# A whole-layer kernel: expert outputs stored by block and gathered by token at the end, a zero fill of their buffer, and an earlier place for the last modulation weights

**Profiler page.** The page is one execution under the profiler, slowest core; times in us unless marked ns, Lnnn a source line. Parts: engine busy times, 40 slices in busy tenths (PEclk is TensorE's granted clock), DMA queues, the critical chain, the costliest instruction groups (busy, mean ns, idle before and its releaser), DMA issues. The chain is left out here.

```text
span 1304.4 us, 16842 instructions
## 1 busy us (share of the span) xinstructions
PE 1125.7 (86%) x7213; PEld 583.3 (45%) x7213; DVE 388.4 (30%) x644; ACT 219.2 (17%) x443; POOL 162.6 (12%) x211
## 2 busy tenths in 40 slices
PE   6999999999998897989899993988988878887771
PEld 5543344644555555979645451333323333333330
DVE  3244427233005444345522335111111101111105
ACT  4011213221003552424200120000000000000002
POOL 2100001050102443223100000010000000000000
PEclk7899999799996997989899995989989998888995
DMA  9512534325605000000082536999999999999975
GB/s 363 201 65 96 200 114 169 129 85 184 183 26 136 1 1 26 4 2 4 19 311 96 219 124 263 400 428 427 427 427 427 429 426 427 428 427 427 427 297 204
DMA packets 56757, 295.17 MB, mean 226 GB/s; under 512 B 8755, under 2 KB 15253, under 8 KB 43113
## 3 DMA queue, kind: packets, MB, share of 16 engines
q1 hardware_dynamic: 48362, 278.02, 53.3%
q0 software_dynamic: 6016, 11.87, 2.5%
q10 hardware_dynamic: 2304, 4.20, 0.8%
HBM read 284.61 MB, written 16.79 MB: 231 GB/s over the span
## 5 line engine op out<-in xcount | busy, mean ns | idle before, releaser
L2368 PE MATMUL ps<-ring,zrT 128*64 128x512 f32 x704 | 169.4, 638 | 33.3 <-issue 30.4
L894 PE MATMUL ps<-ring,uT 128*128 128x512 f32 x384 | 168.6, 596 | 0.6 <-PE ps L825 0.6
L2388 PE MATMUL ps<-ring,hdT 128*64 128x512 f32 x352 | 122.4, 632 | 6.0 <-issue 4.0
L2368 PEld LDWEIGHTS ps<-ring,zrT 128*64 128x64 f32 x704 | 58.1, 146 | 135.6 <-issue 135.1
L885 PE MATMUL ps<-uT,ring 128*128 128x512 f32 x256 | 115.1, 608 | 2.0 <-DVE uT L619 1.4
L894 PEld LDWEIGHTS ps<-ring,uT 128*128 128x128 f32 x384 | 72.1, 191 | 91.5 <-issue 91.5
L2171 DVE TENSOR_TENSOR zrT<-zrT,ps 128x512 f32<-128x512 f32 x16 | 11.0, 687 | 289.0 <-PE ps L2368 289.0
L2368 PE MATMUL ps<-mg,zrT 128*64 128x512 f32 x160 | 73.2, 612 | 7.4 <-issue 7.4
L885 PEld LDWEIGHTS ps<-uT,ring 128*128 128x128 f32 x256 | 49.0, 194 | 67.4 <-issue 66.4
L1977 ACT ACTIVATE zrT<-ps 128x512 f32<-128x512 f32 x16 | 9.6, 597 | 412.6 <-PE ps L2368 412.6
L1902 POOL DMA_INDIRECT y_dram<-zrT,y_at x16 | 16.3, 1017 | 437.1 <-DVE zrT L2180 437.1
(11 more groups left out here) (383 smaller groups left out, 1478.0 us busy)
## 6 DMA issues: line engine op xcount, KB each, us to landing
ring<-in_moe_w_gate_dram SPq DMA_DIRECT2D x22, 2048.0 KB, 30.0
ring<-in_moe_w_up_dram SPq DMA_DIRECT2D x22, 2048.0 KB, 33.6
ring<-in_moe_w_down_dram SPq DMA_DIRECT2D x22, 2048.0 KB, 32.7
ring<-in_w_in_dram SPq DMA_DIRECT2D x8, 2048.0 KB, 13.9
ring<-in_w_ada_dram SPq DMA_DIRECT2D x8, 2048.0 KB, 9.2
mod<-in_moe_w_up_dram SPq DMA_DIRECT2D x5, 2048.0 KB
mg<-in_moe_w_up_dram SPq DMA_DIRECT2D x5, 2048.0 KB, 30.8
uT<-in_moe_w_down_dram SPq DMA_DIRECT2D x5, 2048.0 KB, 36.0
```

The source lines that it names most:

```text
L894: ins = pe.matmul(ps[:, n % 4, :], uT[:, k, P * i:P * i + P], w, start=(k == 0), stop=(k == KD - 1))
L2368: ins = pe.matmul(ps[HALF * r:HALF * r + HALF, "gu".index(kind), :], xgT[:, b % 2, k, HALF * r:HALF * r + HALF], w[r][:, k, :], start=(k = ...
L2388: ins = pe.matmul(ps[HALF * r:HALF * r + HALF, 2 + c, :], hdT[:, j, HALF * r:HALF * r + HALF], w[r][:, j, 512 * c:512 * c + 512], start=(j ...
```

**Starting point.**

- time, median of 3: 1306.52 us (1306.26 to 1309.21)
- time of the profiled execution: 1306.26 us
- its span: 1304.4 us
- TensorE busy: 1125.7 us (86%)
- VectorE busy: 388.4 us (30%)
- ScalarE busy: 219.2 us (17%)
- GpSimd busy: 162.6 us (12%)
- DMA: 295.17 MB, of them 16.79 MB written to HBM

**Task.**

```python
# T = 512 tokens, D = 1024, one layer; all float32
mod = silu(c) @ w_ada + b_ada                       # 6 x 1024 modulation values, sh1 sc1 gt1 sh2 sc2 gt2
u = rmsnorm(h, norm_mix_g) * (1 + sc1) + sh1
z = u @ w_in                                        # rwkv columns, attention columns, 2 x 1024 gate columns
merged = gates[0] * (rwkv7(zr) @ p_rwkv) + gates[1] * (nsa(zn) @ p_nsa)
h = h + gt1 * (merged @ w_out)
u2 = rmsnorm(h, norm_ffn_g) * (1 + sc2) + sh2
h = h + gt2 * hier_moe(u2, ...)                     # 32 experts, 2 per token
out = rmsnorm(h, norm_final_g)

# hier_moe: the 2T (token, expert) entries are sorted by expert and cut into blocks
def expert_block(xblk, e):
    return (silu(xblk @ w_gate[e]) * (xblk @ w_up[e])) @ w_down[e]
y = segment_sum(yb * buf_w[:, None], buf_tok)       # the two weighted results of each token are added
```

**Patch.** It has three parts.

1. Expert outputs. A block is now stored to its own 128 rows of `y_dram` (row = 128 x block + place); a column of `y_at` is the block's rows, pushed out of bounds where the place is empty. The table of entries and its eight matmuls go; in their place VectorE keeps `row_y`, the row of each token's two results. At the end GpSimd, in place of SyncE, fetches the eight 128-row tiles with indirect DMAs over `row_y`.
2. `y_dram` grows from 1024 to 3968 rows of 4 KB (16.25 MB) and is filled with zeros once, by one DMA that GpSimd issues in the first stage after its product for c = 0, from the zeroed tile `vrep`.
3. The modulation units 9, 10 and 11 are loaded one after another ahead of all four merge-gate units. VectorE sums each unit from 4 on one tile earlier, the last two at the first tile of gate logits, and TensorE and ScalarE follow two tiles after it.

```diff
--- before.py
+++ after.py
@@ -89,7 +89,7 @@
     parts["place"] = i[:, None]
     parts["steps"] = np.broadcast_to(HALF * np.arange(1, T // HALF), (P, T // HALF - 1))
     parts["tile_down"] = np.broadcast_to(NT - np.tile(np.arange(NT), 2), (P, 2 * NT))
-    parts["entry_down"] = np.broadcast_to(2 * NT - np.arange(2 * NT), (P, 2 * NT))
+    parts["y_row"] = i[:, None] + P * np.arange(NPAIR)[None, :]
 
     late = lambda k: 2 if k == "headspread" else 1 if k.startswith("lvl") else 0
     at, cols, n, common = {}, [], 0, 0
@@ -128,12 +128,11 @@
     win_unit("kcvc", NSA0 + 512, 256)
     ada_unit(8)
     win_unit("kv", NSA0 + 768, 512)
-    ada_unit(9)
-    for n in range(4):
-        j, b = n // 2, n % 2
-        win_unit(f"zg{b}{j}", GATE0 + D * b + 512 * j, 512)
-        if n < 2:
-            ada_unit(10 + n)
+    for u in (9, 10, 11):
+        ada_unit(u)
+    for j in range(2):
+        for b in range(2):
+            win_unit(f"zg{b}{j}", GATE0 + D * b + 512 * j, 512)
     for name in ("k", "v"):
         units.append((f"w1{name}", [(0, P, (16, 256), A[f"cmp_w1_{name}"][0].rearrange("(l q) f -> q l f", q=P))]))
     units.append(("p_rwkv", [(0, P, (4, D), A["p_rwkv"][0].rearrange("(j p) n -> p j n", j=4))]))
@@ -191,7 +190,7 @@
         gates_dram = nc.dram_tensor("gates_dram", [2, T, D], F32).ap()
         mod_dram = nc.dram_tensor("mod_dram", [1, 2, D], F32).ap()
         u2_dram = nc.dram_tensor("u2_dram", [T, D], F32).ap()
-        y_dram = nc.dram_tensor("y_dram", [2 * T, D], F32).ap()
+        y_dram = nc.dram_tensor("y_dram", [NBLK * P, D], F32).ap()
 
         def C(name):
             a, b = at[name]
@@ -324,6 +323,7 @@
             "acc modp mod zp ze zbz shift".split())
         c_ld, c_pe, c_kc, c_blk, c_g1, c_th, c_h, c_kT, c_dve, c_v0 = (
             sem(f"c_{n}") for n in "ld pe kc blk g1 th h kT dve v0".split())
+        c_fill = sem("c_fill")
         s_gd = [sem(f"s_gd{n}") for n in range(2)]
         (w_ld, w_th, w_kk, w_sq, w_ss, w_lp, w_e, w_rk, w_use, w_b, w_A, w_rn, w_pool, w_job,
          w_jobA, w_jobD) = (
@@ -346,15 +346,14 @@
         last_of = {u: n for n, (_, u, _, _) in enumerate(ztiles) if u}
 
 
-        ada_at, u, now = [], 4, 0
+        ada_at, u = [], 4
         for _, name, _, _ in ztiles:
             ada_at.append([])
-            now = index[name] if name else now
-            while u < 12 and index[f"ada{u}"] < now + RP - 1:
+            while u < 12 and index[f"ada{u}"] < (index[name] if name else NU) + RP - 1:
                 ada_at[-1].append(u)
                 u += 1
-        ada_at = [[]] + ada_at[:-1]
         ada_later = [[], []] + ada_at[:-2]
+        ada_later[-1] = ada_later[-1] + ada_at[-2] + ada_at[-1]
 
 
         jobs = [(9, "H", 0), (11, "S", 0), (12, "S", 1), (13, "S", 2), (14, "S", 3), (14, "V", 0), (15, "V", 1),
@@ -437,6 +436,11 @@
                     pool.wait_ge(w_e, 3 * (c + 1))
                     pool.wait_ge(w_A, c + 1)
                     pool.tensor_tensor(bt[:, c, :], av[:, :], eis[c % 2][:, :], ALU.mult).then_inc(w_b, 1)
+                    if c == 0:
+                        pool.wait_ge(c_v0, 2)
+                        pool.dma_start(y_dram.rearrange("(p b) (a d) -> p (b a) d", p=P, a=2),
+                                       vrep[:, :].unsqueeze(1).to_broadcast([P, 2 * NBLK, 512]))\
+                            .then_inc(c_fill, 16)
 
                 for i in range(NT):
                     pool.wait_ge(s_ze, 21 + i)
@@ -673,6 +677,7 @@
                         dve.wait_ge(c_h, 1)
                     else:
                         dve.wait_ge(c_v0, 2)
+                        dve.wait_ge(c_fill, 16)
                         link(dve.scalar_tensor_tensor(h3, h2, 1.0, hx, ALU.add, ALU.mult))
                         h3v = h3.rearrange("p (t g n) -> p t g n", t=2, g=2)
                         for t in range(2):
@@ -1662,11 +1667,12 @@
 
 
         h = alloc(top, "h", [P, NT, D])
+        row_y = alloc(top, "row_y", [P, NT, 2], I32)
         wts = alloc(top, "wts", [P, NT, 2])
         slots = alloc(top, "slots", [P, NBLK], I32)
         over = alloc(top, "over", [1, 16], I32)
-        idx = alloc(top, "idx", [P, 2], I32)
-        y_at = alloc(top, "y_at", [P, NBLK], I32)
+        idx = alloc(top, "idx", [P, 1], I32)
+        y_at = alloc(top, "y_at", [P, NPAIR], I32)
         gf = mod[:, 0, :]
         eps = alloc(top, "eps", [P, 1])
         fss, frt = (alloc(top, f"f{n}", [P, NT]) for n in ("ss", "rt"))
@@ -1723,9 +1729,8 @@
         at_place = rb("at_place", [P, 2 * NT, P], BF16)
         oh_blk = rb("oh_blk", [P, 2 * NT, NBLK])
         at_block = rb("at_block", [P, 2 * NT, 2, NBLK], BF16)
-        at_entry = rb("at_entry", [P, 2 * NT, NBLK], BF16)
         hi = rb("hi", [P, NBLK])
-        hi2 = rb("hi2", [P, NBLK])
+        yfar = rb("yfar", [P, NPAIR])
         in0 = rb("in0", [1, OVER, E])
         NS = T // HALF - 1
         nst = rb("nst", [P, E, NS])
@@ -1745,14 +1750,14 @@
         y_st = [sem(f"y_st{q_}") for q_ in range(2)]
         e_xT, e_xe, e_g, e_sl, e_u, e_hd, e_hT, e_he, e_d, e_y = (
             sem(f"e_{n}") for n in "xT xe g sl u hd hT he d y".split())
-        v_ld, v_idx, v_row, v_x, v_xT, v_xe, v_g, v_sl, v_hd, v_hT, v_he, v_d, v_y, v_st, v_seen = (
-            sem(f"v_{n}") for n in "ld idx row x xT xe g sl hd hT he d y st seen".split())
+        v_ld, v_idx, v_x, v_xT, v_xe, v_g, v_sl, v_hd, v_hT, v_he, v_d, v_y, v_st, v_seen = (
+            sem(f"v_{n}") for n in "ld idx x xT xe g sl hd hT he d y st seen".split())
 
         gu = [A[f"moe_w_{n}"][0].rearrange("e (p k) n -> e p k n", k=KD) for n in ("gate", "up")]
         dn = A["moe_w_down"][0].rearrange("e (p j) n -> e p j n", j=4)
         order = (1, 2, 0, 5, 3, 4, 6, 7, 8)
-        x_clear, r_ya, r_ent = sem("x_clear"), sem("r_ya"), sem("r_ent")
-        y_rows = y_dram.rearrange("(j i p) d -> i j p d", j=2, p=P)
+        x_clear, r_ya = sem("x_clear"), sem("r_ya")
+        y_rows = y_dram.rearrange("(b p) d -> b p d", p=P)
 
         def place_of(kind, b, half):
 
@@ -1777,7 +1782,7 @@
                 elif turns == 0 and s_ == 7:
                     eng.wait_ge(n2_row, 16 * NT)
                 elif turns == 0 and s_ == 8:
-                    eng.wait_ge(r_ent, 1)
+                    eng.wait_ge(r_tab, 1)
                     eng.wait_ge(r_ov, 1)
                 else:
                     eng.wait_ge(unit_free[s_], turns + fills[s_])
@@ -1803,7 +1808,7 @@
             if v > 0:
                 eng.wait_ge(s_, v)
 
-        def further(eng, first, body, last=None):
+        def further(eng, first, body):
 
             eng.wait_ge(r_ov, 1)
             n_over = eng.value_load(over[0:1, OVER:16], min_val=0, max_val=OVER)
@@ -1811,8 +1816,6 @@
                 first()
                 with eng.Fori(0, OVER) as v:
                     body(v)
-                if last is not None:
-                    last()
 
 
         ya = [(uT, mg)[j][:, :, :].rearrange("p a b -> p (a b)")[:, D * i:D * i + D] for i in range(NT) for j in range(2)]
@@ -1859,15 +1862,7 @@
                     sp.wait_ge(v_d, v + 1)
                     sp.sem_inc(v_seen, 1)
 
-                def last():
-                    sp.wait_ge(v_st, 16 * OVER)
-
-                for q_ in range(2):
-                    sp.wait_ge(y_st[q_], 16 * (NPAIR // 2))
-                further(sp, first, body, last)
-                for i in range(NT):
-                    for j in range(2):
-                        sp.dma_start(ya[2 * i + j], y_rows[i, j]).then_inc(f_in[2 * i + j], 16)
+                further(sp, first, body)
                 sp.wait_ge(m_wr, 80)
                 sp.wait_ge(m_h0, 16)
                 sp.wait_ge(f_ld, 16)
@@ -1900,7 +1895,7 @@
                 def store(b):
                     pool.wait_ge(e_y, 2 * b + 2)
                     pool.indirect_dma_start(y_dram, bass.IndirectOffsetOnAxis(ap=y_at[:, b:b + 1], axis=0), yo[:, b % 2, :],
-                                            None, bounds_check=2 * T - 1, oob_is_err=False)\
+                                            None, bounds_check=NBLK * P - 1, oob_is_err=False)\
                         .then_inc(y_st[b % 2], 16)
 
                 pool.wait_ge(r_sl, 1)
@@ -1920,22 +1915,26 @@
 
                 def body(v):
                     pool.tensor_copy(idx[:, 0:1], slots[:, bass.ds(v + NPAIR, 1)]).then_inc(v_idx, 1)
-                    pool.tensor_copy(idx[:, 1:2], y_at[:, bass.ds(v + NPAIR, 1)]).then_inc(v_row, 1)
                     pool.wait_ge(v_idx, v + 1)
-                    pool.sem_inc(v_seen, 1)
-                    pool.wait_ge(v_row, v + 1)
                     pool.sem_inc(v_seen, 1)
                     pool.indirect_dma_start(xg[:, 0, :], None, u2_dram,
                                             bass.IndirectOffsetOnAxis(ap=idx[:, 0:1], axis=0),
                                             bounds_check=T - 1, oob_is_err=False).then_inc(v_x, 16)
                     pool.wait_ge(v_y, 2 * v + 2)
```

(27 more changed lines are left out.)

**Outcome.** New time over old: 1.0161, so slower.

The changed kernel takes 1328.45 us, median of four runs (1325.71 to 1330.05), against 1306.55 us for the kernel before beside it. The ratio is 1.0161, 95% interval 1.0138 to 1.0183: slower by 21.9 us. The profiled execution took 1324.34 us with a span of 1322.7 us, 18.3 us above the span before; the trace explains these 18.3 us, and the timed runs lie a little above it.

A forecast was written before the change was run, and what follows sets the result against it. TensorE was taken to bound the first stage, and weight transfers, starting after the routing chain, the expert stage. Terms 0 + 0.5 + 4 + 1.5 gave +6 us: 1312.5 us, range 1305 to 1327 us.

The forecast's parts named there:

- The main cause: First stage, gate-logit tiles: TensorE wants modulation column 11 at 250.8 us, its sum ends near 255 us: +4 us.
- The step that failed: First stage: fill begun near 202.3 us with 4 MB of loads lasts until about 250 us; column 11's load lands near 249.
- The waits behind it: Gate-logit tiles: VectorE's last two sums take 6 us each from about 240.3 us; TensorE wants both at 250.8 us.
- The half clock: First stage: spreading a column takes 2.1 us, up to twice that at clock 0.50; two columns 0 to +4, taken +1.5 us.
- The end: Final reload: GpSimd gathers cost about 1 us each to issue, first lands within 3.2 to 4 us, later ones keep up: +0.5 us.
- The routing: Before the expert stage: removed work is off the critical path and the entry-table product's successors replace it: 0 us.
- The slower one: First stage: issuing the fill holds GpSimd until it drains; next decay product 20 us late, ScalarE and TensorE wait; no chance given.
- The faster one: Fill drains before 237 us, TensorE is not held, gathers start sooner than SyncE's reload: 1305 us; no separate chance given.

**Why the prediction was right in its direction and wrong in its size.**

The prediction was 1312.5 us, +6 us, with a range up to 1327 us; measured were 1328.45 us, +21.9 us.

**The main cause was named, and its size was missed by a factor of four.** The change puts a 16.25 MB zero fill beside the loads of the first stage and at the same time makes TensorE want the last modulation column in the middle of the small gate-logit tiles, 13 us after its load is issued. TensorE stood idle for 15.66 us there; the prediction had said 4 us. With the fill moved to the attention stage the wait was 2.97 us, and the excess over the kernel before fell from 1.61% to 0.68%. With the fill kept and the old order restored, TensorE waited for no load and the excess was 0.23%. With only the first half of the fill left in the first stage, it was through at 236.7 us, and the wait was 2.98 us. So it takes both: a fill that still runs when this load is issued, and an order in which TensorE soon wants it.

**The step that failed: when the load of unit 11 lands while the fill runs.** The prediction began the fill near 202.3 us, added 4 MB of loads to its bytes, divided by 430 GB/s, had all of it through at about 250 us and the load of modulation unit 11, which the last column is summed from, landed at 249 us. VectorE's sum of that unit could start only at 259.7 us. In the trace's DMA records the packets of the fill ran from 210.2 to 262.5 us, beside 5.0 MB of loads, at 408 GB/s in all. So the fill's end came 12.5 us later than forecast: 7.9 us because its first packet moved that much later (6.3 us of it after GpSimd had started the instruction), the rest by more bytes and a lower rate. That the load lands at about the end of the fill held within 3 us; the end of the fill did not.

**What slowed the load.** Its 22.8 us have two parts. Its first packet moved 5.1 us after its issue, against 1.3 us in the kernel before; why stays open. From there to the landing it took 17.7 us, against 8.0 us. For this part the records show the reason: between 243 and 254 us the fill moved 744 packets and the loads 745, but a packet of the fill was 4096 bytes and one of these loads 2048 bytes, so the loads got 1.5 of 4.6 MB, one third. The Trainium skill, "DMA: Bandwidth & Descriptors", section "Queues, rings and completion order", has each engine take turns between the queues at the granularity of packets; the equal counts agree with it.

**The waits behind it were read right.** VectorE summed unit 10 from 238.2 us (forecast 240.3), a sum took 6 us, and TensorE wanted column 11 at 250.3 us (forecast 250.8). Had 259.7 us stood in the sum for 249 us, it would have given a wait of 15 us.

**The half clock.** The prediction took 1.5 us for spreading the two columns at a granted clock of 0.50, the lower of the two levels (1.2 GHz), to which it fell while TensorE worked on the matmuls of 24 columns, with and without the change. Each column took 4.0 to 4.1 us there and 2.1 us at full clock, so this is +3.9 us. Half of it is given back: the gate-logit tiles took 11.9 us in place of 13.9 us, as the first of them now took 1.9 us in place of 3.5 us, which leaves +1.9 us. TensorE also reached these tiles 2.0 us earlier than in the trace before (237.98, before 239.98 us); 1.3 us of that was there at 70 us already, after a granted clock of 0.83 in the first 60 us against 0.77, and is no effect of the change that can be shown. These terms, 15.7 + 1.9 - 2.0 us, give 15.6 us for the stage, which ended 15.2 us later. With the fill moved one stage later the first stage ended only 2.4 us later than before, wait and half clock together.

**The end was taken too cheaply.** The forecast for replacing SyncE's reload by GpSimd's gathers was +0.5 us; from the last store's issue to the end it took 30.9 us in the changed kernel's trace and 27.4 us before, so +3.5 us, and 30.1 to 31.3 us in the traces of all five kernels with the gathers. With the order and the place of the fill put back the whole kernel was 3.4 us slower than before (ratio 1.0026, 1.0017 to 1.0036). The prediction had thought that each gather costs 1 us to issue and that VectorE, at 1.28 us an addition, would never wait again after the first. The first gathers were spaced 1.24 to 1.28 us, as long as one addition, so no lead was built up, three later ones 1.8 to 2.0 us, and the last landed 7.6 us after its issue, so VectorE waited for later halves too (0.73, 0.67 and 0.91 us). The first gather left 5.06 us after the last store's issue (the plain reload: 4.26 us) and fed VectorE 4.4 us later (3.7 us): +1.5 us up to the first addition, and +2.0 us behind it. Why some gathers take 1.3 to 2.0 us to issue, and not 0.94 us, stays open.

**The routing** was forecast at 0 us, and nothing of it can be seen: VectorE waited 0.40 us for TensorE's table, before 0.36 us, and the difference of 1.2 us at the load behind it is smaller than what this stretch varies between kernels with the same routing (10.3 to 12.5 us).

**Neither of the two ways out that were named came.** The slower one: GpSimd was held for 2.68 us by issuing the fill, not until it drained. The faster one: the fill was through at 262.5 us and not before 237 us, and the first gather left later than the plain reload had. The timed runs (1325.71 to 1330.05 us) lie up to 5.7 us above the profiled one (1324.34 us): three of the four had a mean granted clock of 0.914 or 0.915, the fourth and the profiled one 0.921. Why it was lower there is not shown.

**What to carry to other kernels.**

A background transfer that is free by its place (TensorE bound, DMA engines a third busy) is paid for in latency: while it runs, a foreground load starts later and gets its share by packets and not by need, so a load that lands in 9 us took 23 us here. Before adding one, list the loads issued during its run and the slack of each consumer, and place it where no load has a near consumer; here half of the fill in the same place, or all of it one stage later, took the wait from 15.7 to 3.0 us. A reorder that shortens the distance from load to use and a new transfer that lengthens the load should not go in together: with all the rest of the change in, the fill in the first stage alone made 0.23%, the new order alone 0.68%, both 1.61%. And when such a transfer is reckoned through, its end is the term to check: here its first packet moved 6.3 us after its issue, and the end was 12.5 us off.

**What the runs showed of the hardware that was not expected.**

- Two queues with work shared the DMA engines packet by packet, 744 to 745 in 11 us, so the queue with packets of 4096 bytes moved twice the bytes of the one with 2048 bytes.
- One DMA instruction of 15,872 KB from a broadcast SBUF tile held GpSimd for 2.68 us and was under way for 59.0 us beside the loads of the first stage; its first packet moved 6.3 us after the instruction's start.
- A 2 MB load issued beside that fill moved its first packet 5.1 us after its issue (4.2 us in the kernel with the old order), against 1.3 us with no fill running.
- A row gather of 512 KB on GpSimd had a spacing of 1.24 to 1.28 us at first and of 1.8 to 2.0 us for three of the later ones, against 0.4 to 0.8 us for SyncE's plain loads of the same size.
